# Groups of projection matmuls between the passes of attention

**Profile.** One profiled execution on the slowest core, in us unless ns is written; L12 is line 12 of the kernel. 1 busy time (PEld: TensorE's weight loads), 2 busy tenths in 40 slices (PEclk: granted clock), 3 DMA queues, 4 the chain that ended last, 5 costly groups with the idle time before them and its releaser, 6 DMA issues.

```text
span 3251.6 us, 51706 instructions; the slowest of 8 cores (3245.7 to 3251.6 us)
## 1 busy us (share of the span) xinstructions
PE 3031.9 (93%) x17728; PEld 1530.0 (47%) x17728; DVE 1971.7 (61%) x2761; ACT 1650.5 (51%) x2165; POOL 1110.3 (34%) x1109
## 2 busy tenths in 40 slices
PE   3999999898989999999999999998998989999997
PEld 0444444555555544444444444445655555444443
DVE  6795783656353357559857858737553524663971
ACT  3452352447675954446346324415558588452542
POOL 7373241211222234246526624311213232440631
PEclk9999999999999999999999999999999999999998
DMA  6443353461415035455437434553350500553634
GB/s 141 71 77 62 66 95 60 79 104 32 74 24 82 2 64 87 73 112 120 79 76 157 75 68 75 85 89 63 64 98 8 93 12 14 91 85 63 125 60 97
DMA packets 72747, 244.17 MB, mean 75 GB/s; under 512 B 8080, under 2 KB 8720, under 8 KB 72496
## 3 DMA queue, kind: packets, MB, share of 16 engines
q0 software_dynamic: 53776, 206.95, 38.5%
q1 hardware_dynamic: 17568, 31.81, 3.2%
q10 hardware_dynamic: 1152, 2.10, 0.2%
HBM read 430.85 MB, written 16.78 MB: 138 GB/s over the span
## 4 chain that ended last, share of the span: by engine, by line
PE 73%; DVE 10%; ACT 8%; issue 5%; POOL 2%; DMA 1%; ACTq 0%; DVEq 0%; SPq 0%; POOLq 0%
PE PS L439 30%; PE PS L484 17%; DVE arena L970 6%; ACT arena L906 6%; PE PS L625 6%; PE PS L561 5%; PE PS L654 4%; PE PS L411 3%; PE PS L589 3%; PE PS L356 1%; PE PS L546 1%; DVE xTs L970 1%; DMA arena<-wdn 1%; ACT arena L799 1%; POOL arena L1413 1%
## 5 line engine op out<-in xcount | busy, mean ns | idle before, releaser
L439 PE MATMUL PS<-H,ring 128*128 128x512 bf16 x5632 | 1229.4, 380 | 27.2 <-DVE arena L970 24.5
L970 DVE SCALAR_TENSOR_TENSOR arena<-PS,vecs,arena 128x1023 f32<-128x1023 f32 x704 | 890.8, 1278 | 202.1 <-ACT uh L802 123.1
L439 PEld LDWEIGHTS PS<-H,ring 128*128 128x128 bf16 x5632 | 548.5, 98 | 699.5 <-issue 45.9
L799 ACT ACTIVATE arena<-PS,vecs 128x1024 f32<-128x1024 f32 x352 | 422.9, 1202 | 526.6 <-PE PS L439 525.3
L906 ACT ACTIVATE arena<-PS,kq 128x1024 bf16<-128x1024 f32 (+2 forms) x640 | 584.1, 983 | 117.5 <-PE PS L625 68.5
L484 PE MATMUL PS<-arena 128*128 128x512 bf16 x2816 | 623.8, 380 | 6.7 <-DVE xTs L1161 3.1
L1465 POOL TENSOR_TENSOR arena<-arena 128x1024 bf16<-128x1024 f32 x176 | 416.4, 2366 | 593.1 <-ACT arena L785 592.5
L484 PEld LDWEIGHTS PS<-arena 128*128 128x128 bf16 x2816 | 275.1, 98 | 342.1 <-issue 12.7
L625 PE MATMUL PS<-arena 128*128 128x512 bf16 (+3 forms) x1280 | 340.2, 348 | 65.0 <-ACT arena L906 55.0
L654 PE MATMUL PS<-arena 128*128 128x129 bf16 x4352 | 352.7, 221 | 24.1 <-POOL arena L1523 16.9
L654 PEld LDWEIGHTS PS<-arena 128*128 128x128 bf16 x4352 | 285.9, 98 | 142.4 <-issue 56.6
(11 more groups left out here) (114 smaller groups left out, 2343.9 us busy)
## 6 DMA issues: line engine op xcount, KB each, us to landing
ring<-wup POOLq DMA_DIRECT2D x176, 512.0 KB, 5.9
arena<-wdn POOLq DMA_DIRECT2D x64, 704.0 KB, 6.5
xTs<-xT SPq DMA_DIRECT2D x64, 256.0 KB, 8.9
ring<-wk POOLq DMA_DIRECT2D x32, 512.0 KB, 6.4
ring<-wq POOLq DMA_DIRECT2D x32, 512.0 KB, 7.2
ring<-wv POOLq DMA_DIRECT2D x32, 512.0 KB, 6.2
ring<-wo POOLq DMA_DIRECT2D x32, 512.0 KB, 6.1
outT<-xTs SPq DMA_DIRECT2D x56, 256.0 KB, 4.3
```

The lines of the kernel that those rows point to most:

```text
L439: m = pe.matmul(bank(2 * p + half), lhsT=w[:, kc, 128 * part:128 * part + 128], rhs=H[half][:, kc, :], start=kc == 0, stop=kc == 7)
L799: act.activation(out=y, in_=PS[:, 1024 * p:1024 * p + 1024], func=AF.Identity, bias=vcol(C_CB + l * 44 + ch), scale=vcol(C_CW + (l * 3 + 2 ...
L970: return dve.scalar_tensor_tensor(out=out, in0=in0, scalar=scalar, in1=in1, op0=op0, op1=op1)
```

**Timings so far.**

- median of 3 runs: 3252.09 us (3251.87 to 3252.26)
- the profiled execution, slowest core: span 3251.6 us
- spans of the 8 cores: 3245.7 to 3251.6 us
- TensorE (PE) busy: 3031.9 us, 93%
- VectorE (DVE) busy: 1971.7 us, 61%
- ScalarE (ACT) busy: 1650.5 us, 51%
- GpSimd (POOL) busy: 1110.3 us, 34%
- scores, L625: 1280 matmuls, 340.2 us busy
- values, L654: 4352 matmuls, 352.7 us busy
- exps, L906: 640, 584.1 us busy
- K and Q projection, L561: 1024 matmuls, 241.6 us busy

**Reference program.**

```python
kv = rmsnorm(x, kv_norm) @ w_kv
k = kv[..., :QK_WIDTH].reshape(B, S, 2, N_HEADS, HEAD_DIM)     # 2 keys x 8 heads x 64
v = kv[..., QK_WIDTH:].reshape(B, S, N_HEADS, V_DIM)           # 8 heads x 128
...
q = (h @ wq).reshape(B, S, 2, N_HEADS, HEAD_DIM)
...
s = jnp.einsum('bqchd,bkchd->bchqk', qi, k).astype(jnp.float32) * sm_scale
s = jnp.where(mask, s, jnp.finfo(jnp.float32).min)             # causal
p = jax.nn.softmax(s, axis=-1)
attn = p[:, 0] - lam_full * p[:, 1]
return jnp.einsum('bhqk,bkhe->bqhe', attn.astype(v.dtype), v)
...
o = rmsnorm(o, subln_g) * (1.0 - lam_init)
return o.reshape(B, S, V_WIDTH) @ wo
```

**Change tried.** While attention of tile t runs, TensorE gets a group (eight matmuls of 512 columns, or sixteen of 256) at the ends of passes: K and V of tile 1 during tile 0; the output projection of tile 0 and K and V of tile 2 during tile 1; the output projection of tile 1 and K of tile 3 during tile 2. Tile 3's own attention gets none. Groups alternate between PSUM banks 6 and 7, so the results of a pass have only the one pair of banks 4 and 5 in tiles 0 to 2. In tiles 1 and 2 the stage ahead of attention keeps the Q projection, the turning of the last tile's result and the first output group; the second follows the first two score groups. A V group is emptied by ScalarE as one copy of 512 columns, the keys' squares go from ScalarE to GpSimd, tile 1's result is kept in the place of tile 3's keys, and the normalised input of a tile is made one tile earlier.

```diff
+def slots(t):
+    if t == 0:
+        return [[("k", p // 2)] if p % 2 == 0 else [("v", p // 2)] + [("l", p // 2 - 1)] * (p > 1) for p in range(16)]
+    if t == 1:
+        rest = [("k", 0), ("v", 0), ("o", 4), ("k", 1), ("v", 1), ("o", 5), ("k", 2), ("v", 2), ("o", 6), ("k", 3), ("v", 3), ("o", 7)]
+        out = [[("o", 2)], [("o", 3)]] + [rest[2 * n:2 * n + 2] for n in range(6)]
+        for j in range(4, 8):
+            out += [[("k", j)], [("v", j)]]
+    elif t == 2:
+        out = [[("o", 2 + p)] for p in range(6)] + [[("k", j)] for j in range(8)] + [[], []]
+    else:
+        return [[] for p in range(16)]
+    for j in range(7):
+        out[[p for p in range(16) if ("k", j) in out[p]][0] + 3].append(("l", j))
+    return out
+SLOTS = [slots(t) for t in range(4)]
+FILL = [([("o", 0), ("o", 1)] if t in (1, 2) else []) + sum(SLOTS[t], []) for t in range(4)]
+SLOT = [{el: p for p in range(16) for el in SLOTS[t][p]} for t in range(4)]
...
-    extra = ({2: ("a", s, t + 1)} if t else {}) if t < 3 else {2: ("f", 1, s, 0), 4: ("f", 1, s, 1)}
+    extra = ({2: ("a", s, t + 2)} if t < 2 else {}) if t < 3 else {2: ("f", 1, s, 0), 4: ("f", 1, s, 1)}
...
         def oT(t):
+            if t == 1:
+                return KT[:, :, 1536:2048].rearrange("p h (q d) -> p h q d", q=4)
...
-        def outs(c):
-
+        def outs(t, p):
+            c = p % 2 if t == 3 else 0
             two = PS[:, 2048 + 1024 * c:3072 + 1024 * c].rearrange("p (b x) -> p b x", b=2)[:, :, 0:258]
             return two.rearrange("p b (q d) -> p b q d", q=2)
...
+                def out_proj(T, j, b=None):
                     if j == 0:
                         pe.wait_ge(osub.sem, osub.at(T, 7))
                     r = PLACE[("o",) + T + (j // 2,)]
                     if j % 2 == 0:
                         weights(("o",) + T + (j // 2,))
...
                     if t == 0:
                         pe.wait_ge(xdown.sem, xdown.at(s * 4 + 1, 7, 1))
...
                                           start=kc == 0, stop=kc == 7)
                         i.then_inc(proj_mm.sem, proj_mm.one(T, m))
-                        if m >= 3:
-                            largest(m - 3)
-                        if t and m in (2, 4, 7, 10):
-                            turned((s, t - 1), m // 3)
+                        if t == 0 and m >= 3 or m >= 11:
+                            largest(T, m - 3, 4 + (m - 3) % 2)
+                        elif m == 9 and t:
+                            pe.wait_ge(ofin.sem, ofin.at((s, t - 1), 15))
+                            largest(T, 7, 5)
+                        if t and m in (9, 11, 12, 14):
+                            turned((s, t - 1), (9, 11, 12, 14).index(m))
+                    if t in (1, 2):
+                        largest(T, 13, 5)
+                        out_proj((s, t - 1), 0, 6)
+                        largest(T, 14, 4)
+                        largest(T, 15, 5)
...
+                    pe.matmul(bank(b), lhsT=ones, rhs=squares, start=True, stop=True).then_inc(max_mm.sem, max_mm.one(T, m))
+                def fill(s, t, f):
+                    kind, n = FILL[t][f]
+                    after, b = (s, t + 1), 6 + f % 2
+                    if f >= 2:
+                        emptied(s, t, f - 2)
+                    if kind == "o":
+                        out_proj((s, t - 1), n, b)
+                    elif kind == "l":
+                        largest(after, n, b)
+                    elif kind == "k":
+                        if n == 0:
+                            pe.wait_ge(hnorm.sem, hnorm.at(("a", s, t + 1), 7))
+                        r = PLACE[("k",) + after + (n // 2,)]
+                        if n % 2 == 0:
+                            weights(("k",) + after + (n // 2,))
+                        for kc in range(8):
+                            i = pe.matmul(bank(b), lhsT=ring[r % NRING][:, kc, 128 * (n % 2):128 * (n % 2) + 128], rhs=H[1][:, kc, :],
+                                          start=kc == 0, stop=kc == 7)
+                        i.then_inc(proj_mm.sem, proj_mm.one(after, n))
+                    else:
+                        r = PLACE[("v",) + after + (n // 2,)]
+                        if n % 2 == 0:
+                            weights(("v",) + after + (n // 2,))
+                        for h in range(2):
+                            q = 2 * (n % 2) + h
+                            for kc in range(8):
+                                i = pe.matmul(bank(b, 256 * h, 256 * h + 256), lhsT=H[1][:, kc, 128 * q:128 * q + 128], rhs=ring[r % NRING][:, kc, :],
+                                              start=kc == 0, stop=kc == 7)
+                            i.then_inc(vmm.sem, vmm.one(after, 2 * n + h))
...
-                        bo = 4 + 2 * (p % 2)
+                        bo = 4 + 2 * (p % 2) if t == 3 else 4
                         if i >= 0 and mask_after(t):
                             pe.wait_ge(masked.sem, masked.at(T, p, kp))
                         else:
                             pe.wait_ge(expo.sem, expo.at(T, p, kp))
                         if kp == 0:
-                            if p >= 2:
+                            if t < 3 and p:
+                                pe.wait_ge(ofin.sem, ofin.at(T, p - 1))
+                            elif p >= 2:
                                 pe.wait_ge(ofin.sem, ofin.at(T, p - 2))
+                            elif late(t):
+                                pe.wait_ge(vcp_a.sem, vcp_a.at(T, "pair", 7))
                             else:
                                 pe.wait_ge(vcp_a.sem, vcp_a.at(T, 14))
                                 pe.wait_ge(vcp_v.sem, vcp_v.at(T, 15))
-                                if p and late(t):
-                                    pe.wait_ge(xatt.sem, xatt.at((s, t - 1), 7))
                         for e in range(2):
                             kt = 2 * kp + e
...
                     scores(0)
                     scores(1)
+                    f = 0
                     if late(t):
-                        for j in range(1, 8):
-                            out_proj((s, t - 1), j)
+                        out_proj((s, t - 1), 1, 7)
+                        f = 2
                     v = 0
                     for U in range(len(units)):
                         if U + 2 < len(units):
@@ -670,6 +770,10 @@
                         if units[U][0] == "s":
                             values(U, v)
                             v += 1
+                            if units[U][2] == last:
+                                for _ in SLOTS[t][units[U][1]]:
+                                    fill(s, t, f)
...
+                    pairs(s, t, 15)
                     head_roots(T, 2)
+                def pairs(s, t, p):
+                    for kind, n in SLOTS[t][p]:
+                        if kind == "v":
+                            f = FILL[t].index((kind, n))
+                            act.wait_ge(vmm.sem, vmm.at((s, t + 1), 2 * n + 1))
+                            act.copy(out=Vb[:, 4 * t + 4 + 2 * (n % 2):4 * t + 6 + 2 * (n % 2), n // 2 * 2:n // 2 * 2 + 2, 0:128],
+                                     in_=bank(6 + f % 2).rearrange("p (q h d) -> p q h d", q=2, h=2)).then_inc(
+                                vcp_a.sem, vcp_a.one((s, t + 1), "pair", n))
...
                                 proj_cp.sem, proj_cp.one(T, m))
-                        if m >= 3:
-                            largest(m - 3)
-                        if t and m == 3:
+                        if t == 0 and m >= 3 or m >= 11:
+                            largest(T, m - 3, 4 + (m - 3) % 2)
+                        elif m == 9 and t:
+                            largest(T, 7, 5)
+                        if t and m == 10:
                             sub_norm((s, t - 1), 6)
                             sub_norm((s, t - 1), 7)
+                    if t in (1, 2):
+                        largest(T, 13, 5)
+                        out_add((s, t - 1), 0, 6)
+                        largest(T, 14, 4)
+                        largest(T, 15, 5)
+                        bound()
+                        out_add((s, t - 1), 1, 7)
+                        dve.wait_ge(vmm.sem, vmm.at(T, 15))
+                        for c in range(8):
+                            scaled(("a", s, t + 1), c)
+                        return
                     if t == 3:
                         for j in range(8):
                             out_add((s, t - 1), j, 6 + j % 2)
                             if j < 3:
-                                largest(13 + j)
+                                largest(T, 13 + j, 4 + (13 + j) % 2)
                             elif j == 3:
                                 bound()
                     for n in range(1, 16, 2):
...
-                        extra = [(("a", s, t + 1), c) for c in range(0 if t else 8, 16)]
+                        extra = [(("a", s, t + 1), c) for c in range(8, 16)]
```

(96 more changed lines are left out.)

67 lines of the change are left out of this document (48 added, 19 removed).

**Forecast.** ScalarE and the hand-overs were taken to bound attention, with TensorE slack. Regaining 22 us a sequence less 4 us for the exp's bound gave net 18, 36 for two: 3216 us, range 3190 to 3246.

**Effect.** Change in run time: -0.6%.

The kernel with the change takes 3233.64 us where the kernel before takes 3252.18: a ratio of 0.994, with a 95% interval of 0.9926 to 0.9954. That is 18.5 us less, half of the 36 that were forecast.

A forecast was written before the change was run, and what follows sets the result against it.

The forecast's parts named there:

- What bounds attention: Attention, tiles 0 to 2: ScalarE and hand-overs set the pace; TensorE has 0.63, 0.87 and 1.48 us slack per pass.
- Tile 0: 7 us forecast: Tile 0's attention: filled passes become bound by TensorE and regain 0.45 of 0.63 us, 16 times, 7 us a sequence.
- Tile 1: 12 us forecast: Tile 1's attention: the next exp is ready before the group, so nearly 0.87 us regained, 12 us over 16 passes.
- Tile 2: 3 us forecast: Tile 2's attention: groups follow the mask wait and ScalarE starves; 0.2 us regained in 14 passes, 3 us a sequence.
- The bound's chain: Tiles 1 and 2: lost value projection had hidden last query maximum to exp's bound; 2 us each, 4 us a sequence.
- Between the tiles: Stages ahead of attention: no loss was priced there beyond the chain to the exp's bound.
- The one PSUM pair: Filled passes: value groups wait for VectorE's finish, 1.0 us in each of 46, 92 us, 3308 us; slower 0.11.

**Why the prediction was right in sign, and in size only by half.**

The main cause of the measured outcome is tile 0. With the groups in tile 0's attention alone, and tiles 1 and 2 as before, the kernel took 3226.3 us against 3252.9; the whole change took 3233.6 against 3252.2. By TensorE's unused time (the length of a stage less its matmuls' columns at 0.216 us per 512, as a mean of the cores) the groups of tile 0 alone bring 25.0 us for both sequences and the whole change 22.5. The groups of tiles 1 and 2 regained time in their passes and lost as much in the stages between the tiles, at the start of attention and by the norm that was moved into tile 0. Unused times below are for one sequence.

- **What bounds attention.** The reading that TensorE has hidden slack in a pass, from the period less its columns at 0.43 ns each, was right: the idle time ahead of the scores that an exp ended fell from 55.0 to 25.2 us on the page.
- **Tile 0: 7 us forecast, 0.45 us in each of 16 passes.** Mis-sized low, and near for a reason that was partly luck. Unused time fell by 9.4 us; without the norm that the change also moved into this tile it falls by 11.7. Of this, 6.9 us came from five late passes (10.2 us unused before, 3.4 after), in which TensorE had waited 2.6 and 2.4 us, for an exp and for VectorE, and had then run at 1.2 GHz instead of 2.4 for part of the time (6.3 us in the tile, none with the groups). The other eleven gave 4.8 us, or 0.44 each; a first pass took 3.08 us where 3.69 were spent apart. How much of the 6.9 is the clock and how much the waits was not separated; by the columns that ran at the lower level the clock is at most 2.9.
- **Tile 1: 12 us forecast, "nearly the whole 0.87" in each of 16 passes.** This is the step that failed. Unused time fell by 3.9 us, or 6.9 without the 3.0 us at its start, until the first values, which the forecast priced apart. A late pass with one group regained 0.57 us (5.12 us, where 3.96 and 1.73 were apart). Six of the passes carry two groups, and the second regains nothing: with one group in every pass of tile 1, these six took 11.9 us less for 10.4 us of groups moved out. ScalarE was seen idle 1.75 and 3.66 us behind two groups. The first two passes regained nothing.
- **Tile 2: 3 us forecast, 0.2 us in each of 14 passes.** Right in kind and close: unused time fell by 0.2 us in each of the six passes with an output group, the norm left out, and by 0.4 in each of the eight with a key group. Of the tile's 4.6 us, 2.2 are the norm that left it and -2.1 its start, so the groups gave 4.5.
- **The bound's chain at the start of attention: a loss of 4 us forecast for tiles 1 and 2.** Right: TensorE waited 2.8 and 1.9 us for the first exp, and until the first values 3.0 and 2.1 us more were unused. But curing it would win little: with the chain left out altogether, tile 2 gained 1.6 us and tile 1 lost as much, since VectorE's backlog of eight normalisations held the next pass for 3.6 us instead.
- **Between the tiles: put at nothing, and this failed as well.** The removed projections had hidden another chain, the turning of the last result, whose matmuls now wait 2.8, 2.8 and 2.3 us for ScalarE's copies ahead of tiles 1, 2 and 3. The stages ahead of tiles 2 and 3 leave TensorE unused for 4.0 and 6.0 us where it was 1.6 and 1.4; of the 6.0 at most 1.6 us is the lower clock, granted for 3.4 us there. With tile 3's K groups put back ahead of its attention, the last of them fell back to 1.6.
- **The one PSUM pair.** Named as the way to a slower kernel at 1.0 us a filled pass. It did not come true with the groups there, but the danger was real where they are not: the pair alone, with no group moved, made the kernel 50 us slower (3303.05), and putting back tile 3's K groups cost 7 to 10 us (3240.5), because the passes that had carried them then wait up to 1.45 us for the finish of the pass before. So part of a group's work pays for the pair.

The sum, forecast and measured as unused time: tile 0 7 and 9.4; tile 1 12 and 6.9; tile 2 3 and 4.5 by its groups; the norm that left tile 2 nothing and 2.2; the bound's chain -4 and -5.1; the stages between the tiles nothing and -6.4 (+0.6 ahead of tile 1, which had lost up to 1.3 us to the clock before, then -2.4 and -4.6). The measured ones add up to 11.5, or 23 us for two sequences. In the profiled executions the mean of the eight cores fell by 21.5 us (3248.5 to 3227.0), and the part outside attention grew by 1.6; the medians of the slowest core show 18.5.

**What to carry to other kernels.**

Filler work in a gap is worth the slack of the engine that it runs on only as long as the bounding engine has work queued under it: here one group of 1.73 us regained up to 0.6 us and a second one nothing. Read every pass and not a typical one: over half of the best tile's gain came from five irregular passes. In a stretch with long waits look at the granted clock too, as filling them can bring it back. Before a stage is emptied into another, list every chain that it hid, not just the last one, and price each of them against what is left in the stage. And a change that needs a buffer given up should be tried with the buffer given up alone, since passes that get no filler pay for it.

**What the runs showed of the hardware.**

VectorE operations with two inputs in SBUF stretched while GpSimd squared. In the change's tile 0 an operation on 128x4 elements took 1.03 us, where it took 0.16 in the kernel before (L1257), while GpSimd squared from 619.09 to 621.13:

```profile
619.09 2.04 POOL L1667 TENSOR_TENSOR sqs<-xTs 128x512 bf16<-128x512 f32 x2 [0.58 <-PE PS L728]
620.12 1.03 DVE L1408 TENSOR_TENSOR arena<-arena,vec 128x4 f32<-128x4 f32 x1
622.59 0.56 PE L755 MATMUL PS<-arena 128*128 128x129 bf16 x7 [0.63 <-DVE arena L1093]
```

The finish came later by that much, and TensorE's values waited 0.63 us for it. On this core, the 29 operations of this line with no GpSimd operation on tensors beside them took 0.16 to 0.17 us, the 35 others 0.85 in the median. A normalisation of 128x512 elements that took 0.74 us elsewhere took 4.96 us beside four squares, in the kernel with one group in every pass of tile 1. The Trainium skill, "SBUF — State Buffer", section "Who interferes with whom", says that a VectorE instruction with two SBUF inputs contends with a GpSimd instruction that reads SBUF, that the port pair which they share is an exclusive lock, and that the order of issue decides which of the two blocks. The rows shown agree: the small operation started 0.03 us behind the second square and ended when that square did. The normalisation agrees only in part: it ended 0.55 us behind the last square, but its row starts 0.38 us ahead of the first one, so the order of the rows' starts does not tell which one blocks. It bears on this change because it adds squares of keys to GpSimd and moves those of a norm into tile 0, where attention without them had 6.9 us unused and with them 9.2; how much of these 2.3 us is the port and how much the norm's own matmuls waiting was not separated.
